# The last two mixers of a two-block transformer, with their product chunks in another order

## The diff under test

In each mixer the latent projections' inputs come first, the rope key of 32 columns and the two gates are one product of 68 columns (before, the key stood four times over in 128 columns, with a product of 4 columns for each gate), and the latent heads follow before retention and the mLSTM. The values of retention and of the mLSTM share two chunks, which stand between the latent heads; their gates share two others, which stand between the stages of the states. w_out's latent chunks go ahead of the last head norm, its other chunks behind it. The small stages use other banks, and the head statistics of both token tiles are taken together. The number of chunks is the same.

The core of the diff, first TensorE's program and then VectorE's, with the lines that set the chunks' order at the end (removed lines are shown there alone):

```diff
+        banks = [self.bank(6)[:, 0:384], self.bank(7)[:, 0:384]]
+        for half in range(2):
+            self.used(self.rows(banks, self.chunk(), 384, hT, 4, 4 * half, KT, n=384))
+        bank = self.bank(4)
+        self.used(self.turned([bank[0:KEY_GATES, 0:S]], self.chunk(), KEY_GATES, hT, KT, m=KEY_GATES))
         two_tiles(5)
         self.eng.wait_ge(m.nat_ready, w.next(m.nat_ready))
         self.turn_rows(m.probs[:, 2:4, :], (2, 3), ident, 3)
+        self.eng.wait_ge(m.tables_b_loaded, 16)
+        self.rotate(b_tile(m, KR), 0, rot32, 1)
+        two_tiles(1)
+        self.rotate(b_tile(m, RQ, 2), 0, rot64, 2)
         self.eng.wait_ge(m.hT_ready, w.next(m.hT_ready, 2))
         cq, ckv = ((m.oT_hi[:, a:b, :], m.oT_lo[:, a:b, :]) for a, b in ((8, 10), (10, 11)))
+        c, outs = self.chunk(), []
+        for b in (6, 7, 5):
             bank = self.bank(b)
             outs += [bank[:, 0:S], bank[:, S:2 * S]]
         self.used(self.turned(outs, c, 768, cq, 2))
+        self.rotate(b_tile(m, RK, 2), 4, rot64, 2)
         c, outs = self.chunk(), []
         for b in (2, 3):
             bank = self.bank(b)
             outs += [bank[:, 0:S], bank[:, S:2 * S]]
         self.turned(outs, c, D, ckv, 1)
+        self.used(self.rows([self.bank(1), self.bank(0)], c, D, ckv, 1, 0, 1, col=512))
+        two_tiles(5)
+        self.rotate(b_tile(m, QR, 2), 6, rot32, 2)
+        two_tiles(7)
         self.eng.wait_ge(m.copied, w.next(m.copied, 6))
+        self.eng.wait_ge(m.roped, w.next(m.roped, 4))
+        self.latent_heads(ident)
+        self.states(ident)
...
+        def values():
+            banks = [self.bank(4), self.bank(5)]
             for half in range(2):
+                c = self.chunk()
+                for k in range(4):
+                    last = self.rows(banks, c, 512, hT, 4, 4 * half, KT, ks=(k, k + 1))
+                    if k == 3:
                         self.used(last)
                     yield
+        filler = values()
         pair(0)
         pair(2)
         next(filler)
+        self.eng.wait_ge(m.scans_ready, w.next(m.scans_ready))
+        bank = self.bank(6)
+        for i, row in enumerate((gate_row(m, 2), gate_row(m, 0))):
+            for t in range(TT):
+                last = self.isa.transpose(bank[:, 8 * i + 4 * t:8 * i + 4 * t + 4], row[:, t * P:(t + 1) * P],
+                                          ident[0:4, 0:4])
+        last.then_inc(m.to_dve[6], 1)
+        next(filler)
+        self.turn_probs(0, 6, ident)
         next(filler)
         for h in range(1, 8):
             if h % 2:
                 self.eng.wait_ge(m.pt_ready, w.next(m.pt_ready))
             else:
+                self.weigh_pair(h - 2, v_of, 7, True)
+            self.known.add(6)
+            self.turn_probs(h % 4, 6, ident)
             if h in (1, 3):
                 pair(h + 3)
             next(filler, None)
+            if h >= 6:
+                self.key_rows(RQ, RK, (2 * h - 12, 2 * h - 11))
         assert next(filler, None) is None
+        self.weigh_pair(6, v_of, 7, True)
+        self.known.add(6)
+    def states(self, ident):
+        m, w = self.m, self.w
+        hT = (m.hT_hi, m.hT_lo)
...
+        decays_in(0)
+        decays_in(1)
+        gates = [self.bank(4), self.bank(5)]
+        self.used(self.rows(gates, self.chunk(), 512, hT, 4, 0, KT))
+        self.eng.wait_ge(m.copied, w.next(m.copied, 2))
+        self.out_rows(lambda t, h: r_v(m, t)[:, h * DH:(h + 1) * DH], DH, (m.to_act[6], m.to_act[7]))
+        self.eng.wait_ge(m.conv_out, w.next(m.conv_out, 2))
+        self.key_rows(MQ, MK, range(4))
+        decays_in(2)
+        decays_in(3)
+        self.used(self.rows(gates, self.chunk(), 512, hT, 4, 4, KT))
+        self.out_rows(lambda t, h: v_aug(m, t)[:, h, :], DH + 1, (m.to_dve[6], m.to_dve[7]))
         self.eng.wait_ge(m.oT_ready, w.next(m.oT_ready))
+        acc = []
+        for half in range(2):
+            acc.append([self.bank(2 * half), self.bank(2 * half + 1)])
+            self.used(products(acc[half], self.chunk(), LATENT, False))
+        self.eng.wait_ge(m.nat_ready, w.next(m.nat_ready))
+        self.turn_rows(m.nat[:, :, 0:512], (4, 5), ident, 4)
+        self.coming = {0, 6}
+        self.used(products(acc[0], self.chunk(), OTHERS, True))
         chunk = self.chunk()
+        products(acc[1], chunk, OTHERS, True, (0,)).then_inc(m.to_dve[2], 1)
+        self.used(products(acc[1], chunk, OTHERS, True, (1,)))
...
+        self.roped(0, KR, 1, cos32, sin32)
         self.low_turned((2, 3), m.oT_hi, m.oT_lo, par[:, QKV_NORM:QKV_NORM + 3], (8, 9, 10))
+        self.split(1)
+        self.roped(0, RQ, 2, cos64, sin64)
+        self.split(1)
+        self.roped(4, RK, 2, cos64, sin64)
         self.split(2)
+        self.convolved(5, MQ, par)
+        self.roped(6, QR, 2, cos32, sin32)
+        self.scans()
+        self.split(1)
+        self.convolved(7, MK, par)
+        blocks, scale = m.tab(B_TABLES, "blocks"), (DH + 32) ** -0.5
+        self.subtrahends(0, blocks, scale)
+        self.subtrahends(1, blocks, scale)
+        self.eng.wait_ge(m.to_dve[6], w.next(m.to_dve[6]))
+        self.isa.tensor_copy(m.small[:, AT:AT + 16], m.bank[6][:, 0:16]).then_inc(m.free[6], 1)
+        self.eng.drain().then_inc(m.cols_turned, 1)
+        self.divided(0)
+        self.divided(1)
+        self.subtrahends(2, blocks, scale)
+        self.split(1)
+        self.oT_low(0, 2, (7, 7))
+        self.divided(2)
+        self.subtrahends(3, blocks, scale)
+        self.oT_low(1, 2, (7, 7))
+        self.divided(3)
+        self.split(1)
+        self.oT_low(2, 2, (7, 7))
+        self.oT_low(3, 2, (7, 7))
+        self.eng.drain().then_inc(m.oT_ready, 1)
         for h in range(4):
             self.eng.wait_ge(m.to_dve[h], w.next(m.to_dve[h]))
...
             self.isa.tensor_tensor(m.probs[:, h, S:384], m.bank[h][:, S:384], decay[:, 0:P], ALU.mult) \
                 .then_inc(m.free[h], 1)
             self.eng.drain().then_inc(m.pairs_ready, 1)
+        ret_rows, cell_rows = ([by_head(m.nat[:, t, a:a + S]) for t in range(TT)] for a in (0, S))
+        self.state_pairs((0, 1))
+        self.split(1)
+        self.eng.wait_ge(m.kept, w.next(m.kept, 2))
+        self.head_stats(ret_rows)
+        self.state_pairs((2, 3))
+        self.split(1)
+        self.head_norm(lambda t: ret_rows[t], 0)
+        out = [by_head(m.bank[6 + t][:, 0:4 * (DH + 1)]) for t in range(TT)]
+        d, e = ([m.small[:, a + 4 * t:a + 4 * t + 4] for t in range(TT)] for a in (DEN, EN))
+        for t in range(TT):
+            self.eng.wait_ge(m.to_dve[6 + t], w.next(m.to_dve[6 + t]))
+            self.isa.scalar_tensor_tensor(d[t], out[t][:, :, DH], -1.0, e[t], ALU.mult, ALU.max)
+        self.settle()
+        for t in range(TT):
+            self.isa.tensor_tensor(d[t], out[t][:, :, DH], d[t], ALU.max)
+        self.settle()
+        self.isa.reciprocal(m.small[:, DEN:DEN + 8], m.small[:, DEN:DEN + 8])
+        self.settle()
+        for t in range(TT):
+            self.isa.tensor_tensor(cell_rows[t], out[t][:, :, 0:DH], d[t].unsqueeze(2).to_broadcast([P, 4, DH]), ALU.mult) \
+                .then_inc(m.free[6 + t], 1)
+        self.settle()
+        self.eng.wait_ge(m.gates_out, w.next(m.gates_out))
+        for t in range(TT):
+            self.isa.tensor_tensor(m.nat[:, t, S:2 * S], m.nat[:, t, S:2 * S], m.nat[:, t, 768:D], ALU.mult)
+        self.settle()
+        self.head_stats(cell_rows)
+        for t in range(TT):
+            self.isa.tensor_tensor(m.nat[:, t, 0:S], m.nat[:, t, 0:S], m.nat[:, t, 512:768], ALU.mult)
+        self.head_norm(lambda t: cell_rows[t], S)
+        self.eng.drain().then_inc(m.nat_ready, 1)
         self.split(2)
+        self.low_turned((4, 5), m.oT_hi, m.oT_lo, par[:, GN:GN + 4], OTHERS)
+        self.split(1)
+        self.eng.wait_ge(m.w_used, self.w.product_done())
+        self.scaled_half(0, (0, 1))
+        self.split(1)
+        self.normed_by_tokens(LN1, m.rows_loaded, (2, 3))
...
-    out = [chunk_of(cut(0, 256)), chunk_of(cut(256, 256)),
-           chunk_of(np.concatenate([cut(1408, 32)] * 4 + [cut(2464, 8)], 1))]
+    out = []
     def rows(w, k=512):
         out.extend(chunk_of(w[a:a + k]) for a in range(0, w.shape[0], k))
-    rows(cut(512, 512))
     rows(cut(1024, 384))
-    out.extend([chunk_of(cut(1440, 256)), chunk_of(cut(1696, 256))])
-    rows(cut(1952, 512))
+    keys_and_gates = np.zeros((D, KEY_GATES), np.float32)
+    keys_and_gates[:, 0:32] = cut(1408, 32)
+    keys_and_gates[:, GATE_I:GATE_I + 4], keys_and_gates[:, GATE_F:GATE_F + 4] = cut(2464, 4), cut(2468, 4)
+    out.extend([chunk_of(keys_and_gates), chunk_of(cut(0, 256)), chunk_of(cut(256, 256))])
     uq = w_uq.reshape(256, 8, 96)
     out.append(chunk_of(np.concatenate([uq[:, :, 0:64].reshape(256, 512), uq[:, :, 64:].reshape(256, 256)], 1)))
     ukv = w_ukv.reshape(128, 8, 128)
```

(160 more changed lines are left out.)

208 lines of the change are left out of this document (69 added, 139 removed).

## What the kernel has to compute

```python
def hybrid_mixer(x, pos, w_in, ret_gn_w, mla_q_norm_w, mla_w_uq, mla_kv_norm_w, mla_w_ukv, conv_w, conv_b, b_i, b_f, mlstm_gn_w, w_out):
    bsz, s, _ = x.shape
    hcat = x @ w_in
    offsets = np.cumsum(IN_SIZES_2)[:-1].tolist()
    (r_q, r_k, r_v, r_g, c_q, c_kv, k_r, m_q, m_k, m_v, m_o, m_i, m_f) = jnp.split(hcat, offsets, axis=-1)
    rq = rope(to_heads(r_q, RET_HEADS), pos)
    rk = rope(to_heads(r_k, RET_HEADS), pos)
    ret = retention(rq, rk, to_heads(r_v, RET_HEADS))
    ret_out = jax.nn.silu(r_g.astype(jnp.float32)) * head_norm(from_heads(ret), ret_gn_w, RET_HEADS)
    qf = (rms_norm(c_q, mla_q_norm_w) @ mla_w_uq).reshape(bsz, s, MLA_HEADS, MLA_NOPE + MLA_ROPE).transpose(0, 2, 1, 3)
    q_nope, q_rope = qf[..., :MLA_NOPE], rope(qf[..., MLA_NOPE:], pos)
    kvf = (rms_norm(c_kv, mla_kv_norm_w) @ mla_w_ukv).reshape(bsz, s, MLA_HEADS, MLA_NOPE + MLA_V).transpose(0, 2, 1, 3)
    k_nope, v_mla = kvf[..., :MLA_NOPE], kvf[..., MLA_NOPE:]
    k_rope = rope(k_r, pos)
    att_out = from_heads(mla_attention(q_nope, q_rope, k_nope, k_rope, v_mla))
    qk = jax.nn.silu(causal_dwconv(jnp.concatenate([m_q, m_k], -1), conv_w, conv_b))
    mq, mk = qk[..., :MLSTM_W], qk[..., MLSTM_W:]
    ig = (m_i + b_i).transpose(0, 2, 1)
    fg = (m_f + b_f).transpose(0, 2, 1)
    hcell = mlstm(to_heads(mq, MLSTM_HEADS), to_heads(mk, MLSTM_HEADS), to_heads(m_v, MLSTM_HEADS), ig, fg)
    h_gated = jax.nn.sigmoid(m_o.astype(jnp.float32)) * from_heads(hcell)
    mlstm_out = head_norm(h_gated, mlstm_gn_w, MLSTM_HEADS)
    merged = jnp.concatenate([ret_out.astype(x.dtype), att_out.astype(x.dtype), mlstm_out.astype(x.dtype)], -1)
    return merged @ w_out
```

## Baseline

| what | value |
|---|---|
| median of 3 runs | 2475.89 us (2473.7 to 2477.46) |
| the profiled execution | 2476.0 us, its span 2474.4 us |
| TensorE (PE) busy | 2362.0 us, 95% |
| weight load (PEld) busy | 2014.0 us, 81% |
| VectorE (DVE) busy | 1873.1 us, 76% |
| ScalarE (ACT) busy | 1423.5 us, 58% |
| mean granted clock of TensorE | 0.969 of full speed |
| HBM traffic | 248 GB/s over the span |

### One profiled run, no edit

How to read it: one execution, slowest core, us unless ns; L and a number is a source line. 1 busy time by engine, 2 the same in 40 slices (tenths; PEclk the granted TensorE clock), 3 DMA queues, 4 the chain that set the end, 5 groups by cost and what they waited for, 6 DMA issues and landing times.

```text
span 2474.4 us, 36002 instructions
## 1 busy us (share of the span) xinstructions
PE 2362.0 (95%) x13180; PEld 2014.0 (81%) x13180; DVE 1873.1 (76%) x2137; ACT 1423.5 (58%) x1418; POOL 66.4 (3%) x80
## 2 busy tenths in 40 slices
PE   9999999999999989889989879999999999999994
PEld 8877999897789989679978668888888888888883
DVE  4677898757679876654466668888888888888886
ACT  5565544456654435434435437777777777777773
POOL 0100000000000000000000000000000000000000
PEclk9999999999999999789999779999999999999997
DMA  7345555443454544257544229999999999999996
GB/s 292 128 147 187 188 189 188 175 147 130 177 204 177 198 168 176 95 187 238 186 153 155 84 111 397 362 392 361 380 370 381 373 376 376 371 382 368 379 373 234
DMA packets 94150, 615.93 MB, mean 249 GB/s; under 512 B 9808, under 2 KB 17632, under 8 KB 22496
## 3 DMA queue, kind: packets, MB, share of 16 engines
q1 hardware_dynamic: 88544, 591.51, 64.1%
q0 software_dynamic: 5504, 23.04, 2.5%
HBM read 599.30 MB, written 15.20 MB: 248 GB/s over the span
## 4 chain that ended last, share of the span: by engine, by line
PE 74%; issue 10%; DVE 8%; DVEq 3%; ACT 3%; POOL 1%; ACTq 0%; DMA 0%; POOLq 0%
PE bank L318 23%; PE bank L320 22%; PE bank L319 22%; DVE w_lo L608 3%; DVEq L600 2%; ACT w_hi L520 1%; PE bank L389 1%; PE bank L1826 1%; PE bank L466 1%; PE bank L436 1%; PE bank L418 1%; PE bank L426 0%; DVE probs L667 0%; ACT probs L561 0%; PE bank L371 0%
## 5 line engine op out<-in xcount | busy, mean ns | idle before, releaser
L608 DVE TENSOR_TENSOR w_lo<-raw,w_hi 128x2048 fp32r<-128x2048 f32 x550 | 1252.6, 2296 | 331.1 <-ACT w_hi L520 311.4
L520 ACT CAST w_hi<-raw 128x2048 fp32r<-128x2048 f32 x551 | 1052.7, 1913 | 428.4 <-PE bank L320 408.6
L318 PE MATMUL bank<-w_hi,hT_hi 128*128 128x512 f32 (+3 forms) x1296 | 512.7, 396 | 1.7 <-DVEq L2496 1.7
L320 PE MATMUL bank<-w_hi,hT_lo 128*128 128x512 f32 (+3 forms) x1296 | 500.4, 386 | 0.0
L319 PE MATMUL bank<-w_lo,hT_hi 128*128 128x512 f32 (+3 forms) x1296 | 499.7, 386 | 0.0
L318 PE MATMUL bank<-hT_hi,w_hi 128*128 128x256 f32 (+1 forms) x1568 | 450.1, 287 | 6.4 <-DVE w_lo L608 2.6
L320 PE MATMUL bank<-hT_hi,w_lo 128*128 128x256 f32 (+1 forms) x1568 | 445.2, 284 | 0.0
L319 PE MATMUL bank<-hT_lo,w_hi 128*128 128x256 f32 (+1 forms) x1568 | 445.1, 284 | 0.0
L318 PE MATMUL bank<-w_hi,oT_hi 128*128 128x512 f32 x940 | 375.7, 400 | 9.2 <-DVE oT_lo L2509 5.4
L319 PE MATMUL bank<-w_lo,oT_hi 128*128 128x512 f32 x940 | 369.0, 393 | 0.0
L320 PE MATMUL bank<-w_hi,oT_lo 128*128 128x512 f32 x940 | 369.0, 393 | 0.0
(11 more groups left out here) (286 smaller groups left out, 1577.5 us busy)
## 6 DMA issues: line engine op xcount, KB each, us to landing
raw<-in_weights_dram SPq DMA_DIRECT2D x554, 1024.0 KB, 6.2
token_rows<-all_cols SPq DMA_DIRECT2D x11, 512.0 KB, 7.0
arena<-in_norms_dram POOLq DMA_DIRECT2D x4, 1024.0 KB, 7.2
nat<-token_rows POOLq DMA_DIRECT2D x8, 512.0 KB, 8.1
unit_rows<-probs POOLq DMA_DIRECT2D x8, 512.0 KB, 7.7
arena<-in_b_gate_dram POOLq DMA_DIRECT2D x6, 512.0 KB, 3.9
unit_rows<-all_cols SPq DMA_DIRECT2D x4, 512.0 KB, 10.1
tables<-in_tables_b_dram POOLq DMA_DIRECT2D x1, 1216.0 KB, 5.6
```

The costliest lines, as they stand in the source:

```text
L318: mm(out, st[0], mv[0], start=start, stop=False, skip_group_check=True)
L320: return mm(out, st[1], mv[0], start=False, stop=stop, skip_group_check=True)
L520: self.isa.copy(m.w_hi[:, slot, :], m.raw[:, raw, :]).then_inc(m.hi_ready, 1)
L608: self.isa.tensor_tensor(m.w_lo[:, slot, :], m.raw[:, raw, :], m.w_hi[:, slot, :].bitcast(F32), ALU.subtract).then_inc(m.lo_ready, 1)
```

## Measured

Faster: a run takes 1.1% less time than it did.

The changed kernel takes 2449.05 us (median of 4 runs, 2447.64 to 2450.3), the kernel before 2474.8 us beside it: a ratio of 0.989, interval 0.9878 to 0.9902, 25.75 us less. The profiled span went from 2474.4 to 2446.0 us, 28.4 us.

A forecast was written before the change was run, and what follows sets the result against it. It took the kernel as bound by TensorE, busy 95% of the span, except in the last two mixers' small stages. Gains of 11 and 28 us, less 3 us per mixer, left 33 us: 2443 us, range 2422 to 2468.

The forecast's parts named there:

- covered waits alone: Rival for the half thrown-away products: products between the states only cover waits; 11 less 6 us, 2476 us; no chance given.
- The small stages lose time by waits and by the lower clock: Last two mixers, 60 us of small stages: TensorE busy only 49.84 and 48.86 us, clock 0.72 and 0.74.
- The i and f gates' own products: In each mixer, the gates' two four-column products go, riding with the keys' matmuls: 5.5 us per mixer, 11 us for both.
- About 60% of 47 us of idle time and lower clock, 28 us: Small stages of both mixers: large products fill idle time and hold the clock; about 60% of 21 + 26 us, 28 us.
- its ceiling of 26 us: Small stages: most to gain if the clock falls less with TensorE busy, up to 13 us per mixer.
- its ceiling of 21 us: Small stages: most to gain by filling TensorE's idle time, 10.2 and 11.1 us, with large products.
- A new wait at the end: Before the last two w_out chunks: two chunk splits of 2.3 us follow VectorE's head norm; charged 3 us per mixer.
- The other side: Early chunks and end norm: VectorE's work makes TensorE wait 30 us per mixer, clock falling; 2484 us; slower, chance 0.09.
- the whole ceiling of 58 us: Both mixers: most the change could gain, 11 us gates' products, 21 us idle time and 26 us clock.

## Looking back

### Why the prediction was right

The prediction was 2443 us in a range of 2422 to 2468 us; the time is 2449.05 us. It gave 33 us, and 25.75 us came.

**The main cause is the clock of TensorE, held up by the two gate chunks' products (the large products for the gates of retention and of the mLSTM's output) that now stand between the stages of the states (retention's and the mLSTM's small products).** With these products alone put behind the states the kernel took 2470.75 us: 21.7 of the 25.75 us were gone. The same matmuls then kept TensorE busy 141.90 us and not 130.94 us in the first mixer, at a mean granted clock of 0.87 and not 0.94, and idle only 3.2 us longer; over both mixers it was busy 21.7 us and idle 6.2 us longer. That it is the clock more than the covered waits was shown by work that is thrown away: with 11 us of it between the stages, the gates' products still behind them, the clock over 30 us there went from 0.72 to 1.00 and the kernel took 2467.02 us, not more than the 2470.75 us without it, where covered waits alone would have given 2476 us.

The points of the prediction in turn:

- *The small stages lose time by waits and by the lower clock.* Right. Over 60 us of them TensorE's busy time rose from 49.84 to 55.95 us and its clock from 0.72 to 0.91.
- *The i and f gates' own products, 48 matmuls per mixer that now ride with the keys' 24, 11 us, taken whole.* In the mixers of the new order the size is right: with that merged product done three times, 72 matmuls again, the two mixers took 12.7 us more; the time rose by 6 us, with a wide interval, since the stretch behind the first mixer was 3.5 us shorter. By itself the term is not worth 11 us: in the old order, with 42 of the 48 left out, the kernel took 2473.75 us, 2.6 us less, because the clock fell earlier in the states (scores that had taken 0.71 us took 1.23 us). Work saved is not time saved where the clock falls behind it, and a sum of separate terms does not show that.
- *About 60% of 47 us of idle time and lower clock, 28 us.* The mixers of the profile gave 13 us by the clock, half of its ceiling of 26 us, and 6.5 us of idle time, a third of its ceiling of 21 us. I had taken one share for both. One place where the clock did not come back is the front of the latent heads, which now stand right behind the projections and have no large product beside them there: from 977.41 us 32 score matmuls take 7.45 us, at a clock of 0.51.
- *A new wait at the end, 3 us per mixer.* Right: 2.49 us in the first mixer, behind two splits of 4.49 us together.
- *The other side: VectorE packed at the front makes TensorE wait 30 us per mixer.* The place was right, the size was not: the waits at the first softmax of the first mixer grew from 1.02 us to 3.64 us (2.73 + 0.91). With three taps of one convolution left out of VectorE's queue, no wait was left there, and in the second mixer its part for the probabilities fell from 3.01 to 0.22 us. The wait before the first scores was there already and shrank from 3.42 to 2.31 us. The 2484 us given for this side do not follow from the forecast: 60 us on top of 2443 us would be 2503 us; they come out only if the whole ceiling of 58 us, less 6 us, is taken as won first.
- What I had not counted: the clock behind the mixers. 2.2 us were lost there, 1.46 us of them in the feed-forward behind the first one. In its first two stretches of 10 us the clock was 0.50 and then 0.91, where the kernel before had 0.53 and 1.00. In four of the eight kernels profiled the first of these has 0.78 or 0.79, and the feed-forward is about 2 to 3.5 us shorter than in the others (201.9 to 202.0 us against 203.9 to 205.4).

The Trainium skill, "TensorE: Matmul & The Clock Gate", in its section "What's actually happening", says that the throttled clock is the default state and that activity releases it; the trace agrees, since work with no use raised the clock of that stretch from 0.72 to 1.00.

What stays open: how much of the time the merged product is worth in the new order (between about nothing and 11 us), and what decides at which clock the stretch behind a mixer starts. With the shorter convolution the kernel took 2441.86 us; 6.5 us of the gain in its profile lie in those stretches, and they are as short in the kernel with the gates' products behind the states, which has the whole convolution.

### What to carry to other kernels

A stretch of small products costs twice: by its waits, which a list of waits names, and by the lower clock of all that runs in and behind it, which only the granted clock and the durations of like matmuls show. Before rating a saved product, look at whether the clock falls behind it. To test whether large work between small stages helps by the clock or by covering waits, put in work that is thrown away, more of it than the waits could hold: if the clock rises and the time stands or falls, it is the clock. Between two profiles, compare the stretches behind the edited one too, and see whether they have the same clock, before a difference there is put down to the edit.

### What the runs showed of the hardware

- The clock fell while TensorE was shown as busy. With the gates' products behind the states it was busy 28.17 of 30 us, with no wait in the first mixer's states longer than 1.02 us, yet at a mean clock of 0.72; over the states' part of that window alone (1020.90 to 1037.61 us) it was busy 15.78 of 16.71 us at 0.62. The products of the states have 64 to 256 columns; with products of 512 columns between them the clock was 1.00. The Trainium skill, "TensorE: Matmul & The Clock Gate", section "HAM oscillation — how this bites in real kernels", ties the fall to waits between bursts; here the waits were short, so a busy share in a profile is no proof of a held clock.
- Saved time can be lost to an earlier fall of the clock. With the i and f gates' products of four columns cut in the old order TensorE was 6.24 us ahead at retention's outputs and 1.04 us ahead at the cell's, 0.95 us of which it had from the start.
- The cost of added work depends on the clock that it holds up: 22 us of additional matmuls cost 6.7 us, and 11 us of them cost nothing that could be measured.
- One kernel's time moves with the clock from execution to execution: ten runs of the kernel with the gates' products behind the states went from 2462.45 us at a mean clock of 0.973 to 2478.89 us at 0.966.
